# First weight unit and input in pieces over two DMA queues, products of zeros ahead of them, and the output laid out by token halves

**Profiler page.** The page is one execution under the profiler, slowest core; times in us unless marked ns, Lnnn a source line. Parts: engine busy times, 40 slices in busy tenths (PEclk is TensorE's granted clock), DMA queues, the critical chain, the costliest instruction groups (busy, mean ns, idle before and its releaser), DMA issues.

```text
span 2835.1 us, 49593 instructions
## 1 busy us (share of the span) xinstructions
PE 2805.1 (99%) x19049; PEld 2793.5 (99%) x19049; DVE 1554.0 (55%) x2172; ACT 1032.1 (36%) x1131; POOL 123.7 (4%) x136
## 2 busy tenths in 40 slices
PE   8999999999999999999999999999999999999997
PEld 8999999999999999999999999999999999999997
DVE  7666645555355544555666666455554455535553
ACT  5443333333333332333444443443332333333332
POOL 0000021000000000002200000220000000000012
PEclk9999999999999999999999999999999999999999
DMA  6444344444444444444444444444444444444443
GB/s 229 143 146 144 126 150 149 150 148 149 149 150 146 155 149 148 145 151 150 142 138 145 141 149 142 146 148 150 148 151 152 149 148 148 148 150 150 151 150 107
DMA packets 120208, 420.26 MB, mean 148 GB/s; under 512 B 13624, under 2 KB 19008, under 8 KB 120000
## 3 DMA queue, kind: packets, MB, share of 16 engines
q1 hardware_dynamic: 120128, 419.12, 45.3%
HBM read 412.92 MB, written 6.14 MB: 148 GB/s over the span
## 4 chain that ended last, share of the span: by engine, by line
PE 97%; DVE 1%; DMA 1%; ACT 1%; issue 0%; DVEq 0%; SPq 0%; ACTq 0%
PE gb L450 94%; PE ab L456 2%; PE ab L473 1%; DMA raw<-in_weights 1%; DVE w_lo L1035 0%; ACT w_hi L745 0%; PE ab L628 0%; DVE work L1641 0%; DVE work L1163 0%; ACT a_hi L752 0%; DVE work L1195 0%; DVE rt L1048 0%; DVE work L1127 0%; ACT work L803 0%; DVEq L140 0%
## 5 line engine op out<-in xcount | busy, mean ns | idle before, releaser
L1035 DVE TENSOR_TENSOR w_lo<-raw,w_hi 128x1024 fp32r<-128x1024 f32 x768 | 944.5, 1230 | 1187.0 <-ACT w_hi L745 1185.0
L745 ACT ACTIVATE w_hi<-raw 128x1024 fp32r<-128x1024 f32 x770 | 815.7, 1060 | 1668.5 <-PE gb L450 1660.4
L450 PE MATMUL gb<-a_hi,w_hi 128*128 128x320 f32 x4224 | 1316.0, 312 | 10.1 <-DVE a_lo L1042 9.6
L450 PE MATMUL gb<-a_lo,w_hi 128*128 128x320 f32 x4224 | 1307.3, 309 | 0.0
L450 PE MATMUL gb<-a_hi,w_lo 128*128 128x320 f32 x4224 | 1307.3, 309 | 0.0
L450 PEld LDWEIGHTS gb<-a_hi,w_hi 128*128 128x128 f32 x4224 | 794.6, 188 | 11.8 <-DVE a_lo L1042 9.8
L450 PEld LDWEIGHTS gb<-a_lo,w_hi 128*128 128x128 f32 x4224 | 794.6, 188 | 1.2
L450 PEld LDWEIGHTS gb<-a_hi,w_lo 128*128 128x128 f32 x4224 | 794.2, 188 | 0.0
L450 PE MATMUL gb<-b_hi,w_hi 128*128 128x320 f32 x1920 | 594.0, 309 | 0.0
L450 PE MATMUL gb<-b_hi,w_lo 128*128 128x320 f32 x1920 | 593.7, 309 | 0.0
L450 PE MATMUL gb<-b_lo,w_hi 128*128 128x320 f32 x1920 | 593.6, 309 | 0.0
(11 more groups left out here) (166 smaller groups left out, 782.6 us busy)
## 6 DMA issues: line engine op xcount, KB each, us to landing
raw<-in_weights SPq DMA_DIRECT2D x770, 512.0 KB, 3.3
out_y<-work SPq DMA_DIRECT2D x4, 640.0 KB, 3.3
out_c<-work SPq DMA_DIRECT2D x8, 257.0 KB, 5.6
x<-in_x SPq DMA_DIRECT2D x3, 640.0 KB, 9.2
work<-m_scratch SPq DMA_DIRECT2D x8, 192.0 KB, 5.0
work<-in_ret_tables SPq DMA_DIRECT2D x8, 160.0 KB, 3.5
work<-in_ml_state SPq DMA_DIRECT2D x8, 128.5 KB, 5.1
work<-in_w_pool SPq DMA_DIRECT2D x1, 1024.0 KB, 13.6
```

Of the source, the lines that this page charges most:

```text
L450: last = nc.tensor.matmul(bank(b, m), w[:, at:at + P], v[:, t:t + T], start=kg == k == n == 0, stop=kg == groups - 1 and k == UK - 1 and n ...
L745: nc.scalar.activation(w_hi[:, at:at + UW], raw[:, at:at + UW], ACT.Copy).then_inc(hi_ready, 1)
L1035: V.tensor_tensor(w_lo[:, at:at + UW], raw[:, at:at + UW], w_hi[:, at:at + UW].bitcast(F32), ALU.subtract).then_inc(lo_ready, 1)
```

**Starting point.**

| what | value |
|---|---|
| median of 3 runs | 2838.67 us (2837.21 to 2838.69) |
| the profiled execution, own time | 2836.91 us |
| the profiled execution, span of the profile | 2835.1 us |
| TensorE products (PE), busy | 2805.1 us, 99% of the span |
| VectorE (DVE), busy | 1554.0 us, 55% |
| ScalarE (ACT), busy | 1032.1 us, 36% |
| DMA over the span | 420.26 MB, 148 GB/s |

**Reference program.**

```python
def trunk(x, ...):
    for l in range(DEPTH):                    # DEPTH = 2
        h = rms_norm(x, norm_mix[l])
        if l == 0:
            y = retention_pool_mixer(h, ...)  # w_in_a, 8 heads, pooling, w_out_a
        else:
            y = mlstm_mixer(h, ...)           # w_in_c, 8 heads, w_out_c
        x = x + y
        x = x + conv_ffn(rms_norm(x, norm_ffn[l]), ...)   # w_up, w_gate, w_down
    return rms_norm(x, norm_final)            # and the new states

def rms_norm(x, g):
    return x * rsqrt(mean(x * x, -1) + EPS) * g
```

**Modification.** SyncE now loads unit 0 in four pieces (one for each of its input blocks) and no longer the norm's first columns and the first four tiles of x, which ScalarE's queue loads (1, 1 and 2 tiles). Units 4 to 6 stand between the loads of x, of the constants and of the tables; the pooling weights come after unit 15. ScalarE and VectorE split the first four tiles of x and the four pieces of unit 0 one by one, and TensorE runs unit 0 block by block, after three products of a tile of zeros. At the end VectorE adds the last two tiles one at a time, ScalarE squares each by itself and has the root's table loaded ahead, and z and y are laid out as two halves of 160 tokens: the reciprocal is taken by halves, and y is multiplied and stored in four pieces of 8 tiles by 160 tokens.

```diff
+        def y_piece(ap, g):
+            return ap[:, g * KT // 2 * HALF:(g + 1) * KT // 2 * HALF]
+
+        def z_tile(t):
+
+            return z.rearrange("p (h k t) -> p h k t", h=2, k=KT)[:, :, t, :]
...
@@ SyncE
-            sp.dma_start(cols[:, 0:KT], cols_in[:, 0:KT]).then_inc(mix_loaded, 16)
-            load_x(0, 0, 2)
-            load(Unit(0))
-            load_x(1, 2, 2)
+            for k in range(UK):
+                part = slice(k * UM * P, (k + 1) * UM * P)
+                sp.dma_start(raw[:, part], weights[0][:, part])\
+                    .then_inc(first_raw[k] if k < UK - 1 else raw_loaded[0], 16)
             load(Unit(1))
-            load_x(2, 4, 4)
+            load_x(3, 4, 4)
             load(Unit(2))
             load(Unit(3))
-            load_x(3, 8, 4)
-            load_x(4, 12, 4)
+            load_x(4, 8, 4)
+            load(Unit(4))
+            load_x(5, 12, 4)
             sp.dma_start(con[:], consts_in).then_inc(con_loaded, 16)
-            sp.dma_start(cols[:, KT:], cols_in[:, KT:]).then_inc(cols_loaded, 16)
+            load(Unit(5))
             sp.dma_start(ret_table, ret_tables_in[0]).then_inc(ret_table_loaded, 16)
             sp.dma_start(ret_s0, ret_state_in[0]).then_inc(ret_s0_loaded, 16)
+            load(Unit(6))
+            sp.dma_start(cols[:, KT:], cols_in[:, KT:]).then_inc(cols_loaded, 16)
+            for j in range(7, 16):
+                load(Unit(j))
             sp.dma_start(w_pool, w_pool_in).then_inc(w_pool_loaded, 16)
-
-            for j in range(4, 16):
-                load(Unit(j))
...
-                sp.dma_start(y_out[:, g * 4 * T:(g + 1) * 4 * T], z[:, g * 4 * T:(g + 1) * 4 * T])\
-                    .then_inc(y_stored, 16)
+                sp.dma_start(y_piece(y_out, g), y_piece(z, g)).then_inc(y_stored, 16)
@@ TensorE
+            def warm_up():
+                pe.wait_ge(zeros_ready, 1)
+                for n in range(3):
+                    small(ab[:, 1, 0:T], std[:, 0:P], std[:])
+
+            def first_unit():
+
+                for k in range(UK):
+                    if k < UK - 1:
+                        pe.wait_ge(first_w, k + 1)
+                    else:
+                        pe.wait_ge(lo_ready, 1)
+                    if k % 2 == 0:
+                        pe.wait_ge(first_a, k // 2 + 1)
+                    else:
+                        pe.wait_ge(a_ready, k // 2 + 1)
+                    for m in range(UM):
+                        at, t = (k * UM + m) * P, k * T
+                        for n, (w, v) in enumerate(((w_hi, a_hi), (w_hi, a_lo), (w_lo, a_hi))):
+                            last = nc.tensor.matmul(bank(0, m), w[:, at:at + P], v[:, t:t + T],
+                                                    start=k == n == 0, stop=False)
+                last.then_inc(unit_used, 1)
+
+            warm_up()
+            first_unit()
+            unit(Unit(1), 0, 4, a_hi, a_lo, 1)
-            for kg in range(4):
+            for kg in range(1, 4):
                 pe.wait_ge(a_ready, 2 * kg + 2)
...
-            norm(4, ((last_squares, 1), sq_last[:, 0:T], sq_last[:, T:2 * T]))
+            pe.wait_ge(sq_done, 4)
+            small(ab[:, 0, 0:T], ones, sq_sum[:], stop=False)
+            for m in range(2):
+                pe.wait_ge(last_squares, m + 1)
+                last = small(ab[:, 0, 0:T], ones, sq_last[:, m * T:(m + 1) * T], start=False, stop=m == 1)
+            last.then_inc(norm_sum, 1)
@@ ScalarE
+            def first_part(k):
+
+                act.wait_ge(x_loaded[min(k, 2)], 16)
+                nc.scalar.activation(tile(a_hi, k), tile(x, k), ACT.Copy, scale=col("mix0", k))\
+                    .then_inc(a_hi_ready if k % 2 else first_a_hi, 1)
+                at = slice(k * UM * P, (k + 1) * UM * P)
+                act.wait_ge(first_raw[k] if k < UK - 1 else raw_loaded[0], 16)
+                nc.scalar.activation(w_hi[:, at], raw[:, at], ACT.Copy)\
+                    .then_inc(first_w_hi if k < UK - 1 else hi_ready, 1)
+
+            act.dma_start(cols[:, 0:KT], cols_in[:, 0:KT]).then_inc(mix_loaded, 16)
+            for n, (first, count) in enumerate(((0, 1), (1, 1), (2, 2))):
+                at = slice(first * T, (first + count) * T)
+                act.dma_start(x[:, at], x_in[:, at]).then_inc(x_loaded[n], 16)
             nc.scalar.preload_act_table(ACT.Sqrt)
+            act.wait_ge(mix_loaded, 16)
...
-            act.wait_ge(pair_taken, PR_END)
-            nc.scalar.activation(sq_last, tiles(x, KT - 2), ACT.Square).then_inc(last_squares, 1)
+            nc.scalar.preload_act_table(ACT.Sqrt)
+            for m in range(2):
+                act.wait_ge(last_added, m + 1)
+                nc.scalar.activation(sq_last[:, m * T:(m + 1) * T], tile(x, KT - 2 + m), ACT.Square)\
+                    .then_inc(last_squares, 1)
             z_of(KT // UM - 1)
             norm(4)
@@ VectorE (its first_part answers to ScalarE's: a_lo of a tile, then w_lo of a piece)
+            V.memset(std[:], 0.0).then_inc(zeros_ready, 1)
+            V.memset(k_pad[:, T:3 * P], 0.0)
             dve.wait_ge(mix_loaded, 16)
-            V.memset(k_pad[:, T:3 * P], 0.0)
...
-            add_to_x(KT // UM - 1, 1, UNITS, PR_END)
-            norm(4)
+            used(UNITS)
+            for m in range(2):
+                t = KT - 2 + m
+                V.tensor_tensor(tile(x, t), bank(1, m), tile(x, t), ALU.add).then_inc(last_added, 1)
+            dve.wait_ge(norm_std, 5)
             dve.wait_ge(z_ready, KT // UM)
-            for q in range(4):
-                y = z[:, q * 4 * T:(q + 1) * 4 * T].rearrange("p (k t) -> p k t", k=4)
-                V.tensor_tensor(y, y, rt[:].unsqueeze(1).to_broadcast([P, 4, T]), ALU.mult).then_inc(y_ready, 1)
+            for tokens in range(2):
+                at = slice(tokens * HALF, (tokens + 1) * HALF)
+                V.reciprocal(rt[:, at], std[:, at]).then_inc(rt_half, 1)
+                dve.wait_ge(rt_half, tokens + 1)
+                for half in range(2):
+                    y = y_piece(z, 2 * tokens + half).rearrange("p (k t) -> p k t", k=KT // 2)
+                    V.tensor_tensor(y, y, rt[:, at].unsqueeze(1).to_broadcast([P, KT // 2, HALF]), ALU.mult)\
+                        .then_inc(y_ready, 1)
```

More of the change, by code:

```diff
@@ L160, in trunk_kernel @@
         used = [0]
+        HALF = T // 2
         def piece(width, restart=False):
@@ L259, in trunk_kernel @@
         raw_loaded = [sem(f"raw_loaded{s}") for s in range(RING)]
-        x_loaded = [sem(f"x_loaded{n}") for n in range(5)]
+        x_loaded = [sem(f"x_loaded{n}") for n in range(6)]
+        first_raw = [sem(f"first_raw{k}") for k in range(UK - 1)]
+        zeros_ready, first_a_hi, first_w_hi, first_a, first_w = sems(
+            "zeros_ready first_a_hi first_w_hi first_a first_w")
         mix_loaded, cols_loaded, con_loaded, w_pool_loaded, ret_table_loaded, ret_s0_loaded, c_loaded = sems(
@@ L268, in trunk_kernel @@
         norm_sum, norm_std, rt_ready = sems("norm_sum norm_std rt_ready")
-        first_squares, first_sum, last_squares, z_ready = sems("first_squares first_sum last_squares z_ready")
+        first_squares, first_sum, last_added, last_squares, z_ready, rt_half = sems(
+            "first_squares first_sum last_added last_squares z_ready rt_half")
         dve_step, = sems("dve_step")
@@ L461, in first_norm, with norm @@
                 small(ab[:, 0, 0:T], ones, first_sq[:, 0:T]).then_inc(norm_sum, 1)
-            def norm(k, more=((con_loaded, 16),)):
+            def norm(k):
                 pe.wait_ge(sq_done, k)
[L466 to L470, removed]
+                small(ab[:, 0, 0:T], ones, sq_sum[:]).then_inc(norm_sum, 1)
             def turn(out, src, width, parts=P):
@@ L795, in pool_upper @@
                 last.then_inc(pool_hi, 1)
+            def first_part(k):
[10 more added lines that the diff above has]
+                act.dma_start(x[:, at], x_in[:, at]).then_inc(x_loaded[n], 16)
             nc.scalar.preload_act_table(ACT.Sqrt)
+            act.wait_ge(mix_loaded, 16)
             for q in range(4):
-                a_upper(2 * q, "mix0", x_loaded[q + 1 if q else 0], 16)
-                split(Unit(2 * q))
-                a_upper(2 * q + 1, "mix0", x_loaded[q + 1], 16)
+                if q == 0:
+                    for k in range(UK):
+                        first_part(k)
+                else:
+                    a_upper(2 * q, "mix0", x_loaded[q + 2], 16)
+                    split(Unit(2 * q))
+                    a_upper(2 * q + 1, "mix0", x_loaded[q + 2], 16)
                 split(Unit(2 * q + 1))
@@ L859, in z_of @@
                 for m in range(2):
-                    last = nc.scalar.activation(tile(z, p * 2 + m), tile(x, p * 2 + m), ACT.Copy,
+                    last = nc.scalar.activation(z_tile(p * 2 + m), two(tile(x, p * 2 + m), HALF), ACT.Copy,
                                                 scale=col("final", p * 2, m))
@@ L1183, in pool_lower, with first_part @@
```

(29 more changed lines are left out.)

**After the run.** Change in run time: -0.21%.

| | before | changed |
|---|---|---|
| median of 12 runs | 2838.56 us (2836.72 to 2838.98) | 2832.39 us |
| ratio | | 0.9979, 95% interval 0.9971 to 0.9986 |
| profiled execution, own time | 2836.91 us | 2830.86 us |
| span of the profile | 2835.1 us | 2829.0 us |
| first product of unit 0 | 9.56 us | 6.33 us |

The kernel became 6.2 us faster. Eleven of its runs took 2830.55 to 2834.15 us; the twelfth took 8039.83 us and isn't in the ratio (without it the median is 2832.25 us). Both profiled executions are about 1.6 us faster than the median of their kernel.

What follows compares the result with a forecast made beforehand. TensorE was taken to set the time, nearly always busy once its first unit has begun, so only start and end could pay: 2838.67 less about 5.1 us (start) and 1.7 us (end) gave 2831.9 us, range 2829.6 to 2834.6.

Steps and rivals of the forecast that it cites:

- The early first product carries the start: Start, unit 0 and its x in four pieces over two queues: first product 3.9 us earlier than 9.56 us.
- First product near 5.7 us: Start: ScalarE's first copy near 4.3 us, then about 0.8 us per piece on ScalarE and VectorE, first product near 5.7 us.
- The zeros shorten the slow stretch by about 1 us, 0.4 us net: Start, TensorE's lower pace: zeros save about half of its 2 us cost; late pieces take some back, 0.4 us net.
- The stops before units 4 and 8 go: 0.8 us: Wait ahead of 40.93 us: unit 4 before the constants and first_qk free of VectorE's backlog bring back 0.8 us.
- The end gives 1.7 us: After the last product: 1.28 us table load off the path, squares some 0.3 us earlier, store perhaps 0.2: about 1.7 us.
- Slower, if small pieces slow the loads: Units 0 to 3: 1 KB rows keep TensorE at the lower pace, adding 8.9 us, about 2840.8 us; chance of slower 0.03.

**Why the prediction was right in the time and wrong in its parts.**

The forecast was 2831.9 us, the kernel took 2832.39: the total is right. Two causes make the 6.2 us. With the old end put back alone the kernel took 2834.49 us, so the end gives 2.1 us and the start 4.1 us. At the start the load order is what decides, unit 4 loaded ahead of the constants, units 5 and 6 ahead of tables and columns, and the pooling weights last: with this alone undone the kernel took 2838.91 us, and the whole gain was gone; with it alone kept at the start (one queue, unit 0 whole, no zeros) it took 2833.44 us.

- **The early first product carries the start (the step that failed).** The prediction gave 3.9 us to the pieces, as the first product would come so much earlier, and 0.8 us to the order, and added the two. The first product did come 3.2 us earlier, at 6.33 us. But pieces, second queue and zeros together are worth 1.05 us on top of the order by the medians (2833.44 to 2832.39), and 1.6 to 2.4 us in the profiles, where the norm's sum behind unit 8 came at 40.53 to 41.30 us instead of 42.92. Without the order they are worth less than nothing: TensorE reached unit 4 before its data, which landed at 23.97 us, stopped for 2.57 us, the next 14 products went at a granted clock of 0.54, and that sum came at 46.70 us, 2.0 us later than in the kernel before. An early first product is worth only what the next units' loads allow. The order and the pieces are no terms of a sum, and the order was a condition of the other.
- **First product near 5.7 us.** It came at 6.33; 0.4 us of the delay is that ScalarE took the first tile of x at 4.71 and not at 4.3, having waited for it. And behind it tiles 2 and 3 of x landed at 7.78 to 9.56 us in five profiles with the new queues and pieces, so units 0, 1 and 2 met stops of up to 1.2 us each; the prediction had taken off some 0.6 us for late pieces.
- **The zeros shorten the slow stretch by about 1 us, 0.4 us net.** Without them the kernel took 2832.16 us, and as many products (12) went at the slow pace in its profile. No gain shows, though runs that spread over 3 us don't exclude a few tenths. The slow stretch itself was read a little wrong: before 14.26 us stand 17 products and not 18, and from the second on they are 267 ns apart and not 261, which hardly changes its price of 2 us.
- **The stops before units 4 and 8 go: 0.8 us.** They went; with the order alone 216 products of units 0 to 8 ran without a stop. As a term by itself it is small in the trace (about 1 us), as forecast; its weight lies in what it spares the early start.
- **The end gives 1.7 us.** In the two profiles 16.36 us became 14.64 from the last pair's add to the end of the span, 1.72 us. The table load is 1.18 us of it beside the new sums, as the kernel without the early load shows in its chain (reciprocal 4.17 us after the add began, instead of 2.99). It is no free-standing term either: in the kernel before TensorE's sums ended at 2822.34 us and the table load at 2822.54, so without the earlier sums the load would have brought some 0.2 us. By the medians the end gives 2.1 us. With the old end TensorE pauses 1.9 us ahead of the last sums, and in the profile of the kernel with the old end alone its granted clock stood at 0.50 for most of them, which made the three sums 3.07 us instead of 1.86. The prediction didn't see this; that it makes the difference between 1.7 and 2.1 us is not shown.
- **Slower, if small pieces slow the loads.** The loads did slow in one arrangement: with all pieces on one queue the DMA engines moved 292 GB/s from 5 to 10 us instead of 390, TensorE stopped for 1.8 us before unit 1, and the kernel took 2833.52 us. With two queues this cost stayed small.

So the errors cancelled, and that the total came so close is partly luck: too much for the first product and the zeros, too little for the order and, by the medians, for the end. How the 4.1 us of the start splits exactly stays open: the profile with the order alone shows 1.8 us, the median of its runs about 3 us (2838.57 less 2.1 less 2833.44), and an execution of the kernel before at its median was not profiled. Which of the moved loads matters most was not run by itself. Between profiles the same code differs by up to 1.17 us where the second layer begins: after a stop of 4.7 us, 24 products take 4.20 to 5.36 us, at a mean granted clock of 0.84 and 0.63. A difference of a microsecond between single profiles, seen behind that place, proves nothing about a start.

**What to carry to other kernels.**

At a start, list what each engine needs in order of time and load it in that order; data that is needed only many units later (here the pooling weights) goes behind the next units of the stream. An earlier first product is worth nothing if the stream behind it is not there: look for the first stop that it will run into, as a stop can cost more than its length (here 2.57 us, and a slow clock for 14 products behind it). At an end, take what needs no data (a table load) ahead of the last product, give TensorE its first piece of the last sum at once, and look for what runs beside a piece before pricing its removal.

**What the runs showed of the hardware.**

- **Two queues share the DMA engines.** Tiles 2 and 3 of x (320 KB) took 4.3 us from issue to landing when all loads of the new start stood on SyncE's queue, and 5.6 us on ScalarE's queue in the changed kernel, where SyncE's queue had issued 3328 KB of other loads before they landed. The Trainium skill (DMA: Bandwidth & Descriptors, "Issuing engines are not separate DMA queues") says that transfers of all issuing engines run on the same 16 DMA engines, and that a second issuer saves only the time to issue. The longer landing fits the first. The time to issue counted here: each issue took some 0.47 us, and the median is 1.1 us longer with one queue than with two.
- **The granted clock in the records can miss the slow stretch at a start.** In the kernel before, products went 267 ns apart (from the second to the seventeenth) at a recorded clock of 1.00; with the pieces of unit 0 undone the same pace, 266 ns, stands at 0.50, the lower level (1.2 GHz). Stretches of both, the kernel before first:

```profile
9.50:14.30 4.80, 4.74 (x18) 4.74 (x19) 3.96 (x7) 4.80 (x8) 0.00 (x0) 1.00 1.03 421
```

```profile
11.80:15.70 3.90, 3.89 (x14) 3.89 (x15) 3.06 (x4) 3.90 (x7) 0.00 (x0) 0.50 0.99 365
```

  The pace of the products, 267 ns against 147 behind the slow stretch, tells more than the column. The Trainium skill (TensorE: Matmul & The Clock Gate, "Seeing it yourself") warns that the recorded clock events have been "observed to be unreliable"; these rows agree.
- **A table load cost its own length and no more.** The row is 1.28 us, and with the load back at the end the time from the last add to the reciprocal grew by 1.18; the root began as the load ended. The Trainium skill (ScalarE: Activation LUTs, "What ACT_TABLE_LOAD costs") gives about 1283 ns for the load, which the row matches, and about 2.66 us with a drain; this path doesn't show the drain, and the measurement decides.
